# Gate and up projections of a two-layer trunk: seven quarter products in place of eight, low parts of the weight operands by GpSimd

**Trace summary.** One profiled execution on the slowest core, in us unless ns is written; L12 is line 12 of the kernel. 1 busy time (PEld: TensorE's weight loads), 2 busy tenths in 40 slices (PEclk: granted clock), 3 DMA queues, 4 the chain that ended last, 5 costly groups with the idle time before them and its releaser, 6 DMA issues.

```text
span 1240.6 us, 17118 instructions
## 1 busy us (share of the span) xinstructions
PE 1225.5 (99%) x7092; PEld 1011.8 (82%) x7092; DVE 435.7 (35%) x772; ACT 450.8 (36%) x670; POOL 588.6 (47%) x280
## 2 busy tenths in 40 slices
PE   9999999999999999999999999999999999999997
PEld 7877887888888888887777889888788888888886
DVE  5556526201011100127679845654511111010105
ACT  4176725322223221215544455542532233221111
POOL 4253444943444343545744347444684444435341
PEclk9999999999999999999999999999999999999999
DMA  7241042333332333332353333124233222324231
GB/s 253 96 142 63 11 161 69 102 102 102 102 100 74 105 122 109 102 102 65 87 125 115 98 107 95 27 69 137 67 103 102 85 92 95 102 85 136 85 102 68
DMA packets 106064, 122.96 MB, mean 99 GB/s; under 512 B 18946, under 2 KB 80580, under 8 KB 105988
## 3 DMA queue, kind: packets, MB, share of 16 engines
q1 hardware_dynamic: 98244, 118.56, 29.8%
q10 hardware_dynamic: 7744, 3.32, 1.1%
HBM read 117.93 MB, written 3.70 MB: 98 GB/s over the span
## 4 chain that ended last, share of the span: by engine, by line
PE 95%; DVE 3%; ACT 1%; issue 1%; ACTq 1%; DVEq 0%
PE bank L1671 27%; PE bank L1673 27%; PE bank L1672 27%; PE bank L2103 4%; PE bank L1702 1%; PE bank L1703 1%; PE bank L1715 1%; DVE stats L1245 1%; DVE x_tm L1243 1%; PE bank L1934 1%; PE bank L2212 1%; PE bank L2049 1%; ACTq L471 1%; ACT w_hi L817 0%; PE bank L2195 0%
## 5 line engine op out<-in xcount | busy, mean ns | idle before, releaser
L682 POOL TENSOR_TENSOR w_lo<-w_raw,w_hi 128x1024 fp32r<-128x1024 f32 (+1 forms) x200 | 470.9, 2376 | 543.2 <-ACT w_hi L817 518.3
L1671 PE MATMUL bank<-x_hi,w_hi 128*128 128x512 f32 x880 | 344.3, 391 | 0.0
L1672 PE MATMUL bank<-x_lo,w_hi 128*128 128x512 f32 x880 | 342.5, 389 | 0.0
L1673 PE MATMUL bank<-x_hi,w_lo 128*128 128x512 f32 x880 | 342.5, 389 | 0.0
L817 ACT ACTIVATE w_hi<-w_raw 128x1024 fp32r<-128x1024 f32 (+1 forms) x200 | 196.3, 1032 | 206.9 <-issue 160.3
L1671 PEld LDWEIGHTS bank<-x_hi,w_hi 128*128 128x128 f32 x880 | 165.2, 188 | 35.1 <-issue 0.8
L1673 PEld LDWEIGHTS bank<-x_hi,w_lo 128*128 128x128 f32 x880 | 165.2, 188 | 34.6
L1672 PEld LDWEIGHTS bank<-x_lo,w_hi 128*128 128x128 f32 x880 | 165.2, 188 | 33.7
L1252 DVE TENSOR_TENSOR f_ab<-bank,f_ab 128x512 f32<-128x512 f32 x44 | 30.4, 692 | 364.8 <-PE bank L1673 364.8
L1673 PE MATMUL bank<-w_hi,h_lo 128*128 128x512 f32 x352 | 136.9, 389 | 0.0
L1671 PE MATMUL bank<-w_hi,h_hi 128*128 128x512 f32 x352 | 136.9, 389 | 0.0
(11 more groups left out here) (296 smaller groups left out, 1251.9 us busy)
## 6 DMA issues: line engine op xcount, KB each, us to landing
w_raw<-ffn_w_gate_dram SPq DMA_DIRECT2D x22, 1024.0 KB, 5.1
w_raw<-ffn_w_up_dram SPq DMA_DIRECT2D x22, 1024.0 KB, 5.1
w_raw<-ffn_w_down_dram SPq DMA_DIRECT2D x20, 1024.0 KB, 5.0
w_raw<-od_w_in_dram SPq DMA_DIRECT2D x16, 1024.0 KB, 5.9
w_raw<-ev_w_in_dram SPq DMA_DIRECT2D x8, 1024.0 KB, 6.1
w_raw<-ev_w_out_dram SPq DMA_DIRECT2D x4, 1024.0 KB, 5.1
w_raw<-od_w_out_dram SPq DMA_DIRECT2D x4, 1024.0 KB, 5.1
x_fm<-x_fm_dram SPq DMA_DIRECT2D x8, 256.0 KB, 6.6
```

Source lines behind the costliest of these rows:

```text
L682: pool.tensor_tensor(w_lo[:, b % 2, c], w_raw[:, b % 2, c], w_hi[:, b % 2, c].bitcast(F32), ALU.subtract).then_inc(w_lo_ready, 1)
L1671: pe.matmul(out_ap, st[0], mv_[0], start=start, stop=False)
L1672: pe.matmul(out_ap, st[0], mv_[1], start=False, stop=False)
L1673: return pe.matmul(out_ap, st[1], mv_[0], start=False, stop=stop)
```

**Starting point.**

- time of 3 runs: 1242.98, 1242.1, 1241.82 us
- profiled execution, span: 1240.6 us
- TensorE products (PE): busy 1225.5 us, 99%
- TensorE weight loads (PEld): busy 1011.8 us, 82%
- VectorE (DVE): busy 435.7 us, 35%
- ScalarE (ACT): busy 450.8 us, 36%
- GpSimd (POOL): busy 588.6 us, 47%
- DMA: 122.96 MB, mean 99 GB/s
- granted TensorE clock: 9 tenths or more of full speed in every slice
- chain that ended last: TensorE 95%, VectorE 3%

**Computes.**

```python
D_MODEL = 1024; SEQ = 512; DEPTH = 2; D_FF = 2816

def _swiglu(x, w_gate, w_up, w_down):
    return (jax.nn.silu(x @ w_gate) * (x @ w_up)) @ w_down

for layer in range(DEPTH):
    mix = mixer(x)                       # even or odd mixer
    x = _layer_norm(ALPHA * x + mix, ln1_g[layer], ln1_b[layer])
    x = _layer_norm(ALPHA * x + _swiglu(x, w_gate, w_up, w_down), ln2_g[layer], ln2_b[layer])
```

**Patch.** For the hidden tiles 2 to 21 of each layer, the gate block (and the up block) of a pair is cut in four quarters of 128 channels x 512 contraction rows, and the normalised x in four quarters of 512 rows x 256 tokens. The 2 x 2 product of quarters is made from seven quarter products in place of eight, with sums of quarters as operands: S1 to S4 of weights, T1 to T4 of x. VectorE makes the weight sums from the raw block for the next pair; ScalarE rounds each of the fourteen weight operands of a pair (512 columns each) into one of eight places, and GpSimd subtracts for each its low part. The results of the quarter products are put together by ScalarE copies and VectorE additions in PSUM and SBUF. In the first pair (tiles 0 and 1) nothing is left out: its products are made for one half of the tokens, then for the other, and the transposes of x ahead of the layer are cut in the same halves and put between other products. The x sums T are made once per layer, by VectorE and, for T3, GpSimd. The rounding of the hidden tiles to their high part moves to the last pair and behind it, into memory that x no longer needs; the affine part of the layer norm ahead moves on GpSimd behind the gate and up weights. The down projection keeps its products.

The core of the diff:

```diff
+PRODUCTS = [("gate", 1), ("gate", 2), ("gate", 4), ("gate", 6), ("up", 1), ("gate", 7), ("gate", 5), ("up", 6),
+            ("up", 2), ("gate", 3), ("up", 5), ("up", 4), ("up", 7), ("up", 3)]
+NPROD = len(PRODUCTS)
+LEFT = {1: "W11", 2: "W12", 3: "S4", 4: "W22", 5: "S1", 6: "S2", 7: "S3"}
+RIGHT = {1: "X11", 2: "X21", 3: "X22", 4: "T4", 5: "T1", 6: "T2", 7: "T3"}
+CHAIN = {1: "U", 6: "U", 5: "U", 3: "U", 2: "Z", 4: "W", 7: "Y"}
+FIRST_LEFT = [(n, side) for n in ("gate", "up") for side in ("W11", "W21", "W12", "W22")]
+NFIRST = len(FIRST_LEFT)
+SUMS = ("S1", "S2", "S3", "S4")
+LOW_BY_VECTOR = ()
+PAIRS = list(range(2, KF, 2))
+NOPER = NFIRST + NPROD * len(PAIRS)
...
     def ffn(layer):
-        for f in range(0, KF, 2):
-            u.extend([("gate", layer, f), ("gate", layer, f + 1), ("up", layer, f), ("up", layer, f + 1)])
+        i = 2 * layer + 1
+        u.extend(("xH", i, 0, j) for j in range(4))
+        u.extend([("gate", layer, 0), ("gate", layer, 1)])
+        u.extend(("xH", i, 1, j) for j in range(4))
+        u.extend([("up", layer, 0), ("up", layer, 1)])
+        for f in PAIRS:
+            u.extend(("pr", layer, f, name, p) for name, p in PRODUCTS)
         for half in range(2):
...
-        h_hi = sb("h_hi", [P, KF, SEQ], F32R)
-        h_lo = sb("h_lo", [P, KF, SEQ], F32R)
+        h_at = here[0]
+        h_raw = sb("h_raw", [P, KF, SEQ])
+        h_lo = sb("h_lo", [P, KF, SEQ], F32R, at=h_at)
+        xt_hi = sb("xt_hi", [P, 3, 4, SEQ // 2], F32R)
+        xt_lo = sb("xt_lo", [P, 3, 4, SEQ // 2], F32R)
+        w_sum = sb("w_sum", [P, 2, 4, 512])
+        u_copy = sb("u_copy", [P, 2, 2, SEQ // 2])
+        xf = sb("xf", [P, KD, SEQ], at=h_at + 6 * SEQ * 4)
...
+        def operand(layer, o):
+
+            b0 = first_block[("gate", layer, 0)]
+            at_ = (o // 4 + w_slot(b0)) % 2, o % 4
+            if o < NFIRST:
+                name, side = FIRST_LEFT[o]
+                return b0 + (name == "up"), side, at_, (name, layer, 1)
+            i, n = divmod(o - NFIRST, NPROD)
+            name, p = PRODUCTS[n]
+            return b0 + 2 * (i + 1) + (name == "up"), LEFT[p], at_, ("pr", layer, PAIRS[i], name, p)
...
+        def place_free(e, layer, o):
+
+            if o >= 8:
+                full(e, operand(layer, o - 8)[3])
...
+        def raw_used(e, b):
+
+            layer = blocks[b][0][1]
+            last = max(o for o in range(NOPER) if operand(layer, o)[0] == b and operand(layer, o)[1][0] == "W")
+            operand_low(e, layer, last)
+            if blocks[b][0][2] > 0:
+                e.wait_ge(s["sums"], sums_count(b, SUMS[-1]))
...
+            def operands_low(layer, o0, o1):
+
+                for o in range(o0, o1):
+                    if operand(layer, o)[1] in LOW_BY_VECTOR:
+                        continue
+                    hi, lo = operand_at(layer, o)
+                    operand_high(pool, layer, o)
+                    pool.tensor_tensor(lo, operand_in(layer, o), hi.bitcast(F32), ALU.subtract).then_inc(s["op_lo_pool"], 1)
+
+            def gate_and_up(layer):
+
+                operands_low(layer, 0, NFIRST)
+                pool.wait_ge(s["xh_lo"], 8 * (layer + 1))
+                pool.tensor_tensor(x_sum[:, 3, :, :], xf[:, 4:KD, HT:SEQ], xf[:, 0:4, HT:SEQ], ALU.subtract)\
+                    .then_inc(s["x3_sum"], 1)
+                operands_low(layer, NFIRST, NFIRST + 3)
+                hi, lo = xr_all("T3")
+                pool.wait_ge(s["xt_hi_ready"], 4 * layer + 3)
+                pool.tensor_tensor(lo, x_sum[:, 3, :, :], hi.bitcast(F32), ALU.subtract).then_inc(s["xt_lo_pool"], 1)
+                operands_low(layer, NFIRST + 3, NOPER)
...
+            def operand_to_high(layer, o):
+
+                b, side = operand(layer, o)[0:2]
+                if side[0] == "W":
+                    act.wait_ge(w_landed[b % 2], 16 * (b // 2 + b % 2))
+                else:
+                    act.wait_ge(s["sums"], sums_count(b, side))
+                if o % 4 == 0 and o < 8:
+                    b0 = first_block[("gate", layer, 0)]
+                    act.wait_ge(*block_end[b0 - 2 + o // 4])
+                    low_weights_all(act, b0 - 2 + o // 4)
+                place_free(act, layer, o)
+                act.activation(operand_at(layer, o)[0], operand_in(layer, o), ACT.Copy).then_inc(s["op_hi"], 1)
...
+            def copy_chain(layer, f, name, p, into):
+
+                key = ("pr", layer, f, name, p)
+                full(act, key)
+                take(act.activation(u_copy[:, int(name == "up"), into, :], bank(key)[:, 0:HT], ACT.Copy)
+                     , key)
...
             def ffn(layer):
-                for f in range(0, KF, 2):
-                    b = first_block[("gate", layer, f)]
-                    split_to(b + 1)
-                    for j in range(2):
-                        full(act, ("gate", layer, f + j))
-                        if f:
-                            taken(act, ("up", layer, f + j - 2))
-                        take(act.activation(f_ab[:, j, :], bank(("gate", layer, f + j))[:, :], ACT.Silu),
-                             ("gate", layer, f + j))
-                    split_to(b + 2)
-                    for j in range(2):
-                        taken(act, ("up", layer, f + j))
-                        act.activation(h_hi[:, f + j, :], f_ab[:, 2 + j, :], ACT.Copy).then_inc(s["h_hi_ready"], 1)
-                    split_to(b + 3)
+                into_ffn(layer)
+                for i, f in enumerate(PAIRS):
+                    o0 = NFIRST + NPROD * i + 8
+                    last_pair = f == PAIRS[-1]
+                    for n, (name, p) in enumerate(PRODUCTS):
+                        if p == 1:
+                            if i:
+                                taken(act, ("pr", layer, f - 2, name, 7))
+                            copy_chain(layer, f, name, 1, 0)
+                        if (name, p) == ("gate", 4):
+                            taken(act, ("pr", layer, f, "gate", 2))
+                            act.activation(f_ab[:, 0, HALVES[0]], f_ab[:, 0, HALVES[0]], ACT.Silu)\
+                               .then_inc(s["g_silu"], 1)
+                        if p == 6:
+                            if i:
+                                taken(act, ("pr", layer, f - 2, name, 4))
+                            copy_chain(layer, f, name, 6, 1)
+                        if p == 5:
+                            taken(act, ("pr", layer, f, name, 2))
+                            copy_chain(layer, f, name, 5, 0)
+                        if (name, p) == ("up", 2):
+                            taken(act, ("pr", layer, f, "gate", 7))
+                            taken(act, ("pr", layer, f, "gate", 4))
+                            act.activation(f_ab[:, 1, :], f_ab[:, 1, :], ACT.Silu).then_inc(s["g_silu"], 1)
+                        if (name, p) == ("gate", 3):
+                            key = ("pr", layer, f, "gate", 3)
+                            full(act, key)
+                            taken(act, ("pr", layer, f - 2, "up", 3) if i else ("up", layer, 0))
+                            take(act.activation(f_ab[:, 0, HALVES[1]], bank(key)[:, 0:HT], ACT.Silu), key)
+                        if o0 + n < NOPER:
+                            operand_to_high(layer, o0 + n)
...
+            def weight_sums(b, names):
+
+                layer, f = blocks[b][0][1:3]
+                dve.wait_ge(w_landed[b % 2], 16 * (b // 2 + b % 2))
+                parts = {"S1": ("W21", "W22", ALU.add), "S2": ("S1", "W11", ALU.subtract),
+                         "S3": ("W11", "W21", ALU.subtract), "S4": ("W12", "S2", ALU.subtract)}
+                for name in names:
+                    if f > 2:
+                        old = [o for o in range(NOPER) if operand(layer, o)[0:2] == (b - 2, name)][0]
+                        operand_low(dve, layer, old)
+                    one, two, op = parts[name]
+                    for side in (one, two):
+                        if side[0] == "S":
+                            dve.wait_ge(s["sums"], sums_count(b, side))
+                    one, two = (in_raw(b, side) if side[0] == "W" else sum_of(b, side) for side in (one, two))
+                    dve.tensor_tensor(sum_of(b, name), one, two, op).then_inc(s["sums"], 1)
...
+            def ffn(layer):
+                into_ffn(layer)
+                b0 = first_block[("gate", layer, 0)]
+                for i, f in enumerate(PAIRS):
+                    last_pair = f == PAIRS[-1]
+                    b = b0 + 2 * (i + 2)
+                    unit = {(name, p): ("pr", layer, f, name, p) for name, p in PRODUCTS}
+                    o0 = NFIRST + NPROD * i
+
+                    def chain(name, p):
+                        key = unit[name, p]
+                        full(dve, key)
+                        return bank(key)[:, 0:HT]
+
+                    def half_sums(name, rows):
+
+                        copies = u_copy[:, int(name == "up"), :, :]
```

(150 more changed lines are left out.)

243 lines of the change are left out of this document (210 added, 33 removed).

**Effect.** The edit cost 2.9% of the run time.

The changed kernel takes 1277.8 us (median of 4 runs, 1276.2 to 1279.0) against 1242.3 us before; the ratio is 1.0287, 95% interval 1.0273 to 1.0302. Slower was forecast, but by 14 us, and the time lies inside the range given.

A forecast was written before the change was run, and what follows sets the result against it. GpSimd, about 22.2 us a pair, was to replace TensorE as limit; each layer's last product moves from 239 to 248 us, 1 us returns, twice 8 and a little less gives +14 us: 1,256 us, range 1,224 to 1,282.

The forecast's parts named there:

- Half-width products cost a little over half: On TensorE, 256-column products start every 0.120 us against 0.2267 for 512; a pair falls from 21.8 to 20.2 us.
- The limit moves to GpSimd, about 22.2 us a pair: In the pairs, GpSimd's fourteen low parts, about 18 us, plus 4.2 us of collisions exceed TensorE's 20.2 us.
- nine and a half turns with VectorE: In each pair, VectorE's two-SBUF-operand instructions (weight sums, hidden-row products) take turns with GpSimd, costing it 4.2 us.
- The lengthening of 0.45 us per turn: Each VectorE instruction reading two SBUF operands costs the GpSimd instruction beside it about 0.45 us.
- The strongest rival: VectorE's sums do not lengthen GpSimd's instructions; TensorE stays the limit, about 1,215 us; faster overall was given 0.22.
- the 1.3 us per layer counted for them: Each layer's first pair keeps all its work in half-width products, taking 1.3 us off TensorE's saving.
- the time line of the layer: Per layer: GpSimd starts at about 19 us, then 178, 38 and 12 us; last product at about 248 against 239.
- 1 us was given back at the entry: At each layer's entry, transposes move between products, so about 1 us comes back.
- sums, raw blocks and banks follow GpSimd's pace: In the pairs, these follow GpSimd's pace; the eight operand places only lend a lead once per layer.

**Why the direction was right and the size was not.**

**The main cause of the 35 us: the turns of VectorE's weight sums and GpSimd's low parts.** In this kernel a VectorE instruction with two SBUF inputs and a GpSimd instruction that reads SBUF take turns: each of VectorE's weight sums lengthens GpSimd's low part beside it from 1.29 to 1.74 us and is itself stretched from 0.69 to up to 1.78 us. That keeps a pair of hidden tiles at 21.77 us, what it took before, and the pairs have nothing to set against what the change costs at the two ends of each layer. With sums that read one SBUF operand in place of two, at the same places and of the same length, the kernel took 1233.5 us in place of 1277.8, which is 0.6% under the 1241.3 us of before. When half of the columns of GpSimd's low parts were left out, with VectorE's instructions untouched, it took 1239.6 us. In both TensorE had no gap in the steady pairs, and in the changed kernel GpSimd was busy 60.0 of 60 us.

**Half-width products cost a little over half: right.** The forecast had 168 quarter products a pair at 0.120 us, 20.2 us. Without the turns of the weight sums the pair took 20.16 us, against 21.76 before.

**The limit moves to GpSimd, about 22.2 us a pair: right in kind, 0.4 us too much.** The forecast added fourteen low parts and nine and a half turns with VectorE. The period is 21.77 us, by chance that of the kernel before, so the pairs give and take nothing. The lengthening of 0.45 us per turn was right where a turn falls (1.74 - 1.29). Over the kernel GpSimd is busy 62.2 us less once the sums take no turns, 0.39 us per sum.

**The strongest rival, that the sums slip in without lengthening GpSimd's work, at about 1,215 us: it did not happen.** Even with the turns of the sums taken away the kernel stays at 1233.5 us, so the rival's time was too low as well: entry, first pair and end of the layer cost more than the 1.3 us per layer counted for them.

**The step that failed is the time line of the layer: the last product was put at the end of GpSimd's work, 248 us after the layer begins (the terms given for it add up to 247), and 1 us was given back at the entry.** GpSimd's part of it held: it ended its last low part of layer 0 at 445.5 us, 247.5 us after 198.0, where the layer began before. In part that is luck: the nine pairs took about 4 us less than forecast, and GpSimd was idle for 3.12 us ahead of its first quarter operand and for 3.05 us around the entry's stall, which stand nowhere in the sum. But TensorE ran behind it. The down projection began at 437.6 us before; by the forecast it begins at 445 (198 + 248 - 1), and it begins at 452.0. With what follows behind, three terms make the difference of about 10 us per layer:

- 6.4 us between GpSimd's last low part and the down projection, where the forecast had nothing. The chain that ended last leaves GpSimd at 421.7 us: the last raw block of up weights is loaded only when GpSimd has used the last quarter of the one before (5.17 us, a DMA), VectorE's sums wait for it and for their turns, and only behind them does VectorE empty the bank that TensorE needs, at 436.5 us. From there TensorE runs for 15.4 us with one gap of 0.53 us, while GpSimd is done in 9.0 us: TensorE's own work, started late, sets the end. The forecast had said that sums, raw blocks and banks follow GpSimd's pace; they follow it at a distance that the end of the layer has to pay. The distance does not come from the turns alone: with one-operand sums it was 8.0 us.
- 0.5 us by which GpSimd's own end, 445.5 us, lies behind 445. The 1 us at the entry did not show: the layer's first product starts at 195.1 in place of 198.0 us, but the quarter products begin at 225.2 us, where the second pair of before began at about 220.0 (437.6 - 10 x 21.76). The transposes between other products brought waits of 2.08, 0.45 and 0.42 us and a low clock behind the first, 0.66 of full speed between 200 and 205 us.
- 2.8 us behind the start of the down projection, 1.71 of them the wait for the low part of its second block: the first small products of the next layer start at 601.0 us in place of 583.8, 17.2 us later. GpSimd could not make that low part sooner, as ScalarE, which now rounds hidden tiles there, gave it the block 4.35 us after it had become idle; VectorE's low parts of the hidden tiles then take turns with it, 2.86 us for each in place of 2.42.

Two layers of about 17.5 us are the 35 us measured, against 14 forecast.

**The stall of 8.5 us at the start of the quarter products was not in the prediction.** Behind the first two quarter products TensorE waits for VectorE, which makes four weight sums first (2.82, 1.75, 1.75 and 1.63 us), and runs 24 products at 1.2 GHz afterwards, 2.2 us. As a lever it is weaker than it looks: with the hidden rows put ahead of those sums the kernel took 1277.1 us, the stall having moved to ScalarE's copy behind the same late sums; with one-operand sums for the second pair alone it took 1269.7 us, 4.1 us less in layer 0 by the start of the down projection, and the period stayed. GpSimd, with 3.05 us of idle time around the stall, sets the pace of what follows.

**That GpSimd alone is the limit was too simple.** With two of its fourteen low parts given to VectorE, GpSimd was idle for 10.7 of 60 us and the kernel took 1286.0 us; with the up sums made later it took 1285.3 us, again with idle time on GpSimd. The two engines are tied by turns, by sums that GpSimd needs and by low parts that free VectorE's buffers, and in the changed kernel's pairs GpSimd has no idle time and VectorE less than 0.2 of its time. How the 44 us divide between GpSimd's longer instructions and VectorE's later sums was not separated: each run that shortened one shortened the other.

**What to carry to other kernels.**

Before moving work off a busy TensorE, add up GpSimd's instructions and the two-input SBUF instructions of VectorE as one resource, and then check that the sum is under TensorE's new, shorter time: here 14 x 1.26 + 9.5 x 0.45 = 21.9 us against 20.2. When two engines share that resource, moving an instruction from one to the other frees less than its length; here one SBUF operand fewer in VectorE's sums freed both. Then follow the chain to the last product of the stage: the engine that sets the pace of the middle need not set the end. A stall behind late data moves when only the order is changed, so look for what made the data late before reordering.

**What was not expected of the hardware.**

- A 128x512 VectorE instruction with two SBUF inputs took 0.68 to 0.69 us without GpSimd at work and 1.75 to 1.78 us beside back-to-back GpSimd instructions of 1.29 us; it made GpSimd's longer by only 0.45 us, less than its own 0.69. A 128x512 reduction over single elements, with one SBUF input, took 0.68 us beside the same GpSimd work and left it at a median of 1.30 us.
- Idle time on TensorE cost more than itself in this kernel: after 8.5 us without a product, 24 products started 0.21 us apart in place of 0.12. The clock averaged over the whole changed kernel is 0.987 of full speed; with one-operand sums throughout, where that stall was 2.9 us and the steady pairs had no gaps, it is 0.994.
- In the pairs the weight loads were busy as long as the products: 60.00 of 60 us at about 500 products of 256 columns, where 512-column products left them at 49.70.
